# Prompt attention: a block's values products ahead of, instead of behind, the next head's max products and the transpose of the maxima

## The chip, the cores and the metric

The kernel runs on one core of a Trainium2 chip. The metric is the device time of one launch in microseconds (us). Engines are named as in the profile: PE is TensorE (PEld its weight loads), DVE is VectorE, ACT is ScalarE, POOL is GpSimd, SP is SyncE, which here only issues DMAs.

## What is computed

One layer of a streaming encoder for a prompt of 2048 frames and a running stream of 32 frames with 2048 cached ones. The change lies in the prompt's attention, a causal softmax attention with a forget term, for 8 heads of 64 channels:

```python
logits = jnp.einsum('bqhd,bkhd->bhqk', qblk, k, preferred_element_type=jnp.float32) * scale
logits = logits + cblk.swapaxes(1, 2)[..., None] - ck_t[:, :, None, :]
mask = k_pos[None, :] <= pblk[:, None]
logits = jnp.where(mask, logits, -jnp.inf)
probs = jax.nn.softmax(logits, axis=-1)
return jnp.einsum('bhqk,bkhd->bqhd', probs.astype(v.dtype), v)
```

Around it stand the input norm and projection (`front`), and behind it the attention of the running stream, the merge of the two mixers and the output projection with its norm.

## The kernel before

`rest` runs four stages one after the other on every engine: `prompt_attention`, `sample_attention`, `merge`, `output_norm`. Each stage has one function per engine, written out in order; each engine executes its own list in that order, and semaphores join the lists.

**Blocks.** `prompt_attention` goes head by head. A head has 40 steps, called blocks here and numbered 0 to 39: four groups `q` of 512 queries, and for group `q` the key blocks `kb` of 128 keys, from 0 to 4q+3. Groups begin at blocks 0, 4, 12 and 24. The last four blocks of a group lie on the diagonal and are 512, 384, 256 and 128 queries wide; all others are 512 wide.

**What PE does for a block.** Three kinds of work are interleaved in `tensor`'s inner `head`:

- S, the *scores* (`scores`, L1545, L1546, on the diagonal also a narrow mask product, L1548), for the block three ahead (`LEAD = 3`); they go to one of four banks `at_s`. The last three blocks of a head issue the scores of the next head's first three.
- U, the *max products* (`unit`, L1574, on the diagonal also L1577), for the **next** head: its logits once more, with queries as rows, so that VectorE can take row maxima. There are 40 of them, `step_units(st)` gives blocks 0, 1, 3, 4, 6, 7 ... one and blocks 2, 5, 8 ... 29 two; blocks 30 to 39 have none. They alternate between two banks `at_m`, so product u waits until the reduction of product u-2 is done.
- V, the *values* products (`values`, L1560, L1561, L1562), of this block: probabilities, split in an upper and a lower part, times values. V waits for the lower part of its block (`lo_done`).

In block 31 (`TURN`) `turn` (L1582) transposes the finished negated maxima of the next head.

**What the others do.** ACT: for every block `probs`, two exponentials of `at_s` (L1622, L1623); after those of block 32 `copy_rows` (L1629), which copies the transposed maxima and waits for `turned`; and four copies `upper` (L1606) of the previous head's output. DVE, in block st: the lower part `at_p_lo` (L1653) of block st+1, the reductions `at_piece_max` (L1660) of this block's max products, in some blocks a copy of a finished output bank (L1679), and after the last reduction three small steps (L1667, L1669, L1671) that make the negated maxima; the lower part of block 31 stands behind these. POOL, from the second head on: scaling, gating and splitting the previous head's output (L1713, L1718, L1722), started by a DMA of the reciprocal sums. SP: all loads and stores, among them `max_rows` (L1451), which brings the copied maxima into the next head's query tile; the next head's first scores wait for it. Head 7 has no max products and no transpose.

Of the kernel before, what the change touches and what calls it, by code (L numbers as in the profile page):

```python
# [1373 lines left out]
def prompt_attention(nc, held, s, g_out, lead, causal):  # L1374
    st_ = Stage()
    with ExitStack() as ctx:
# [52 lines left out]
        def step_units(st):  # L1429
            return range(min(NU, st * 4 // 3), min(NU, (st + 1) * 4 // 3))  # L1430
# [6 lines left out]
        def used(h, slots, per):  # L1437
            return per * (h // slots + (1 if h % slots else 0))
# [91 lines left out]
        def tensor(pe):  # L1530
            def scores(h, b, st):
                q, kb = steps[st]
                d = max(0, kb - 4 * q)
                keys, cols = slice(kb * P, (kb + 1) * P), slice(d * P, QW)
                asked = slice(q * QW + d * P, (q + 1) * QW)
                if st == 0:
                    if h == 1:
                        pe.wait_ge(ones_set, 4)
                    if h:
                        pe.wait_ge(main_in[b], used(h, 2, 96))  # L1540
                        pe.wait_ge(m_in[h % 3], used(h, 3, 32))
                pe.wait_ge(p_done, NS * h + st + 1)
                bank = s_bank[st % RING]
                diagonal = kb >= 4 * q
                pe.matmul(bank[:, cols], ks[:, b, keys], qs[:, b, asked], start=True, stop=False)  # L1545
                last = pe.matmul(bank[:, cols], km[h % 3][:, keys], qm[h % 3][:, asked], start=False, stop=not diagonal)  # L1546
                if diagonal:
                    last = pe.matmul(bank[:, d * P:(d + 1) * P], eye_b[:, :], mask_b[:, :], start=False, stop=True)  # L1548
                last.then_inc(s_done, 1)

            def values(h, b, st):
                q, kb = steps[st]
                d = max(0, kb - 4 * q)
                cols = slice(d * P, QW)
                if kb == 0:
                    pe.wait_ge(o_read, NQ * h + q + 1)
                pe.wait_ge(lo_done, NS * h + st + 1)
                r = st % RING
                o = o_bank[q % 2][:, cols]
                pe.matmul(o, v_hi[:, b, kb, :], p_hi[:, r, cols], start=(kb == 0), stop=False)  # L1560
                pe.matmul(o, v_hi[:, b, kb, :], p_lo[:, r, cols], start=False, stop=False)  # L1561
                pe.matmul(o, v_lo[:, b, kb, :], p_hi[:, r, cols], start=False, stop=(kb == 4 * q + 3))\  # L1562
                  .then_inc(pv_done, 1)

            def unit(h, b, u, bank):
                i, c = units[u]
                end = min((c + 1) * QW, (i + 1) * P)
                width = end - c * QW
                if u == 0:
                    pe.wait_ge(max_in[h % 3], 48 * (h // 3 + (1 if h % 3 else 0)))  # L1570
                    if h > 1:
                        pe.wait_ge(rows_done, h - 1)
                pe.wait_ge(unit_read, NU * (h - 1) + u + 1)
                last = pe.matmul(bank[:, 0:width], qm[h % 3][0:HD + 2, i * P:(i + 1) * P], km[h % 3][0:HD + 2, c * QW:end],  # L1574
                                 start=True, stop=(c < i // 4))
                if c == i // 4:
                    last = pe.matmul(bank[:, width - P:width], mask_b[:, :], eye_b[:, :], start=False, stop=True)  # L1577
                last.then_inc(unit_done, 1)

            def turn(h):  # L1580
                pe.wait_ge(split, h)
                pe.transpose(m_bank[0][0:2 * NB, 0:P], neg_max[:, :].bitcast(F32), eye[:, :]).then_inc(turned, 1)  # L1582

            def head(h, b, more=True, ahead=True):
                for st in range(NS):
                    if st + LEAD < NS:
                        scores(h, b, st + LEAD)
                    elif ahead:
                        scores(h + 1, 1 - b, st + LEAD - NS)
                    if more:  # L1590
                        for u in step_units(st):
                            unit(h + 1, 1 - b, u, m_bank[u % 2])
                        if st == TURN:
                            turn(h + 1)
                    values(h, b, st)

            for st in range(LEAD):
                scores(0, 0, st)
            for h in range(H):
                head(h, h % 2, h < H - 1, h < H - 1)  # L1600
# [958 lines left out]
```

## Time and profile before

| | us |
|---|---|
| median of 3 runs | 1993.08 (1988.78 to 1993.47) |
| the profiled execution | 1992.05 |
| its span | 1990.2 |
| prompt attention in it, PE's first scores to last values products | about 1112 to 1556 |

The page of the profile gives busy time per engine over the span. The timelines list instructions in order of start, one row each or merged (x2), with start, busy time and, in brackets, idle time ahead of them and who ended it. A matmul's row shows its whole passage through the engine (0.40 us for 512 columns), while the next may start 0.23 us after it; so PE's pace is read from the distance between starts. The same holds for DVE, where a 512-wide row is 0.68 us long and the next starts 0.60 us after it.

### The profile page before, as it was taken

To read this page: it belongs to the slowest core of one execution; us is meant where nothing else is said; L and a number is where in the kernel's file an instruction comes from. 1 tells how busy PE (TensorE), PEld (TensorE's weight loads), DVE (VectorE), ACT (ScalarE), POOL (GpSimd) and SP (SyncE) were. 2 spreads that over 40 slices of the span, in tenths; PEclk is the share of its full clock that TensorE was granted. 3 is DMA by queue.
4 is the path that set the end of the run, shared out by engine and by line. 5 is a ranking of instruction groups with operands and counts; after the bars stand their busy time and mean duration, and the time that the engine had idled before them with its cause. 6 is when DMAs were issued, how large, how long until landed. Compare 5 with 4: busy or idle time off the path is not lost. (4 is left out here: it accounts for less than half of the span.)

```text
span 1990.2 us, 28779 instructions
## 1 busy us (share of the span) xinstructions
PE 1890.5 (95%) x10726; PEld 1729.3 (87%) x10726; DVE 1315.6 (66%) x2115; ACT 846.9 (43%) x1529; POOL 262.2 (13%) x177
## 2 busy tenths in 40 slices
PE   2899998999999999999999899999999899999998
PEld 2899998999999999999999777777777699998886
DVE  7687988855464555544556588899987644555654
ACT  4354545544343334433323576666667710111100
POOL 4000201000020100000000202333223530000111
PEclk9899999999999999999999899999999999999999
DMA  5489898878889886879897815666544598664441
GB/s 181 164 288 331 278 313 299 279 255 270 298 272 312 307 264 223 284 242 327 256 307 238 199 32 105 128 128 123 123 100 133 170 339 273 209 210 150 144 141 69
DMA packets 272750, 435.99 MB, mean 219 GB/s; under 512 B 63236, under 2 KB 139156, under 8 KB 268476
## 3 DMA queue, kind: packets, MB, share of 16 engines
q1 hardware_dynamic: 272612, 434.16, 69.7%
q8 instruction: 86, 1.41, 0.3%
q14 instruction: 52, 0.43, 0.1%
HBM read 285.18 MB, written 148.78 MB: 218 GB/s over the span
## 5 line engine op out<-in xcount | busy, mean ns | idle before, releaser
L750 ACT ACTIVATE fr_wq<-fr_raw 128x512 fp32r<-128x512 f32 x288 | 177.9, 625 | 202.2 <-PE fr_d L617 136.8
L1653 DVE TENSOR_TENSOR at_p_lo<-at_p,at_p_hi 128x512 fp32r<-128x512 f32 (+1 forms) x320 | 228.3, 722 | 42.6 <-ACT at_p_hi L1623 42.0
L1622 ACT ACTIVATE at_p<-at_s 128x512 f32<-128x512 f32 (+1 forms) x320 | 170.6, 533 | 113.3 <-PE at_s L1546 66.7
L615 PE MATMUL fr_a<-fr_xh,fr_wq 128*128 128x348 f32 x576 | 187.7, 326 | 18.9 <-ACT fr_p L846 17.1
L615 PE MATMUL fr_b<-fr_xh,fr_wq 128*128 128x348 f32 x576 | 189.1, 328 | 16.6 <-DVE fr_u L1161 14.7
L1001 DVE TENSOR_TENSOR fr_wq<-fr_raw,fr_wq 128x512 fp32r<-128x512 f32 x288 | 192.6, 683 | 9.4 <-ACT fr_wq L750 5.7
L615 PE MATMUL fr_c<-fr_xh,fr_wq 128*128 128x348 f32 x576 | 186.8, 324 | 2.5 <-DMA fr_wq<-w_mixed 2.5
L616 PE MATMUL fr_a<-fr_xl,fr_wq 128*128 128x348 f32 x576 | 187.0, 325 | 0.0
L617 PE MATMUL fr_b<-fr_xh,fr_wq 128*128 128x348 f32 x576 | 186.5, 324 | 0.0
L617 PE MATMUL fr_a<-fr_xh,fr_wq 128*128 128x348 f32 x576 | 186.4, 324 | 0.0
L616 PE MATMUL fr_b<-fr_xl,fr_wq 128*128 128x348 f32 x576 | 186.1, 323 | 0.0
L616 PE MATMUL fr_c<-fr_xl,fr_wq 128*128 128x348 f32 x576 | 185.3, 322 | 0.0
L617 PE MATMUL fr_c<-fr_xh,fr_wq 128*128 128x348 f32 x576 | 184.9, 321 | 0.0
L1660 DVE TENSOR_REDUCE at_piece_max<-at_m 128x1 f32<-128x512 f32 (+2 forms) x280 | 162.5, 600 | 13.7 <-PE at_m L1577 8.0
L1623 ACT ACTIVATE at_p_hi<-at_s 128x512 fp32r<-128x512 f32 (+1 forms) x320 | 169.6, 530 | 0.0
L1155 DVE TENSOR_TENSOR fr_res<-fr_c,fr_u 128x348 f32<-128x348 f32 x72 | 37.3, 518 | 178.2 <-PE fr_c L617 178.0
L1560 PE MATMUL at_o<-at_p_hi,at_main 128*128 128x512 f32 (+1 forms) x320 | 130.9, 409 | 3.8 <-DVE at_p_lo L1653 3.8
L615 PEld LDWEIGHTS fr_b<-fr_xh,fr_wq 128*128 128x128 f32 x576 | 109.3, 190 | 20.8 <-issue 18.0
L615 PEld LDWEIGHTS fr_a<-fr_xh,fr_wq 128*128 128x128 f32 x576 | 109.3, 190 | 19.5 <-issue 19.4
L1545 PE MATMUL at_s<-at_main 128*128 128x512 f32 (+1 forms) x320 | 118.4, 370 | 5.1 <-ACTq L1611 5.1
L1546 PE MATMUL at_s<-at_qm,at_km 68*128 68x512 f32 (+1 forms) x320 | 117.9, 368 | 0.0
L1561 PE MATMUL at_o<-at_p_lo,at_main 128*128 128x512 f32 (+1 forms) x320 | 117.3, 367 | 0.0
(313 smaller groups left out, 4614.4 us busy)
## 6 DMA issues: line engine op xcount, KB each, us to landing
fr_wq<-w_mixed SPq DMA_DIRECT2D x192, 512.0 KB, 5.7
fr_raw<-w_tiles SPq DMA_DIRECT2D x96, 512.0 KB, 5.6
w_mixed<-fr_wq SPq DMA_DIRECT2D x96, 512.0 KB, 4.6
mg_gates<-merge_gates SPq DMA_DIRECT2D x40, 416.0 KB, 4.5
fr_raw<-w_tiles SPq DMA_DIRECT2D x48, 256.0 KB, 5.4
merge_gates<-fr_res SPq DMA_DIRECT2D x32, 348.0 KB, 6.7
mixed<-mg_mixed SPq DMA_DIRECT2D x40, 208.0 KB, 3.7
ln_h<-h_rows SPq DMA_DIRECT2D x16, 512.0 KB, 3.5
```

The costliest lines, as they stand in the source:

```text
L615: pe.matmul(to, wh[:, idx, k, :], xh[:, idx, k, :], start=first, stop=False, skip_group_check=skip)
L616: pe.matmul(to, wh[:, idx, k, :], xl[:, idx, k, :], start=False, stop=False, skip_group_check=skip)
L617: last = pe.matmul(to, wl[:, idx, k, :], xh[:, idx, k, :], start=False, stop=end, skip_group_check=skip)
L750: act.activation(wh[:, idx], operand(i, idx), ACT.Copy).then_inc(w_hi[idx], 1)
L1001: dve.tensor_tensor(wl[:, idx], operand(i, idx), wh[:, idx].bitcast(F32), ALU.subtract).then_inc(w_lo[idx], 1)
L1545: pe.matmul(bank[:, cols], ks[:, b, keys], qs[:, b, asked], start=True, stop=False)
L1546: last = pe.matmul(bank[:, cols], km[h % 3][:, keys], qm[h % 3][:, asked], start=False, stop=not diagonal)
L1560: pe.matmul(o, v_hi[:, b, kb, :], p_hi[:, r, cols], start=(kb == 0), stop=False)
L1622: act.activation(p[:, r, cols], s_bank[r][:, cols], ACT.Exp, scale=SCALE)
L1623: act.activation(p_hi[:, r, cols], s_bank[r][:, cols], ACT.Exp, scale=SCALE).then_inc(p_done, 1)
L1653: dve.tensor_tensor(p_lo[:, r, cols], p[:, r, cols], p_hi[:, r, cols].bitcast(F32), ALU.subtract)\
L1660: dve.tensor_reduce(piece_max[:, i, c:c + 1], bank[:, 0:width], AX_X, ALU.max)\
```

## The change

In the inner `head` of `tensor`, the call of `values` for a block moves from behind the block's max products and the transpose to ahead of them. Before, PE's order in a block is S, U, (transpose), V; after, it is S, V, U, (transpose). No instruction is added, removed or altered, and no wait is; the lists of DVE, ACT, POOL and SP are the same.

```diff
                         scores(h, b, st + LEAD)
                     elif ahead:
                         scores(h + 1, 1 - b, st + LEAD - NS)
+                    values(h, b, st)
                     if more:
                         for u in step_units(st):
                             unit(h + 1, 1 - b, u, m_bank[u % 2])
                         if st == TURN:
                             turn(h + 1)
-                    values(h, b, st)
```

PE's list in block 5 of the first head (`at_s` scores, `at_m` max products, `at_o` values products):

```order
 L1546 MATMUL at_s<-at_qm_52,at_km_50 128x512
 L1548 MATMUL at_s<-at_mask_b,at_eye_b 128x128
+L1560 MATMUL at_o<-at_p_hi,at_main 128x512
+L1561 MATMUL at_o<-at_p_lo,at_main 128x512
+L1562 MATMUL at_o<-at_p_hi,at_main 128x512
 L1574 MATMUL at_m<-at_km_51,at_qm_53 128x512
 L1574 MATMUL at_m<-at_km_51,at_qm_53 128x256
 L1577 MATMUL at_m<-at_eye_b,at_mask_b 128x128
-L1560 MATMUL at_o<-at_p_hi,at_main 128x512
-L1561 MATMUL at_o<-at_p_lo,at_main 128x512
-L1562 MATMUL at_o<-at_p_hi,at_main 128x512
 L1545 MATMUL at_s<-at_main 128x384
```

The two max products of the block, with the mask product of the second, now follow the three values products.

PE's list in block 31 of the first head, with the scores of block 34 ahead of it and of block 35 behind:

```order
 L1545 MATMUL at_s<-at_main 128x512
 L1546 MATMUL at_s<-at_qm_52,at_km_50 128x512
+L1560 MATMUL at_o<-at_p_hi,at_main 128x512
+L1561 MATMUL at_o<-at_p_lo,at_main 128x512
+L1562 MATMUL at_o<-at_p_hi,at_main 128x512
 L1582 MATMUL at_m<-at_eye,at_neg_max 32x128
-L1560 MATMUL at_o<-at_p_hi,at_main 128x512
-L1561 MATMUL at_o<-at_p_lo,at_main 128x512
-L1562 MATMUL at_o<-at_p_hi,at_main 128x512
 L1545 MATMUL at_s<-at_main 128x512
 L1546 MATMUL at_s<-at_qm_52,at_km_50 128x512
```

The transpose of the maxima now follows the values products of block 31.

## Rows read from the trace of the kernel before

**Rows 1.** The page, part 1: busy time, share of the span, instructions.

```profile
PE 1890.5 (95%) x10726; PEld 1729.3 (87%) x10726; DVE 1315.6 (66%) x2115; ACT 846.9 (43%) x1529; POOL 262.2 (13%) x177
```

**Rows 2.** Stretches: length, busy of PE, PEld, DVE, ACT, POOL, granted clock, DMA.

```profile
1175.00:1238.00 63.00, 60.98 (x308) 46.52 (x307) 57.22 (x100) 44.05 (x95) 17.18 (x12) 1.00 0.56 107
```

**Rows 3.** Waits of PE's weight loads, 1112 to 1556: us, times, longest.

```profile
PEld at_m L1574 <- DVE at_piece_max L1660: 23.7, 39, 1.0
PEld at_o L1560 <- DVE at_p_lo L1653: 7.6, 15, 0.7
```

**Rows 4.** DVE's timeline, blocks 1 to 10 of a head: start, busy, [idle].

```profile
1286.40 0.42 DVE L1660 TENSOR_REDUCE at_piece_max<-at_m 128x1 f32<-128x256 f32 x1 [0.79 <-PE at_m L1577]
...
1291.68 1.02 DVE L1660 TENSOR_REDUCE at_piece_max<-at_m 128x1 f32<-128x512 f32 x2 [0.24 <-PE at_m L1574]
...
1293.21 0.68 DVE L1653 TENSOR_TENSOR at_p_lo<-at_p,at_p_hi 128x512 fp32r<-128x512 f32 x1
...
1295.95 1.28 DVE L1660 TENSOR_REDUCE at_piece_max<-at_m 128x1 f32<-128x512 f32 x2
...
1298.91 0.69 DVE L1660 TENSOR_REDUCE at_piece_max<-at_m 128x1 f32<-128x512 f32 x1 [0.22 <-PE at_m L1574]
```

**Rows 5.** PE's timeline in the same head, blocks 6 to 8.

```profile
1293.13 0.40 PE L1560 MATMUL at_o<-at_p_hi,at_main 128*128 128x512 f32 x1
...
1293.84 0.28 PE L1545 MATMUL at_s<-at_main 128*128 128x256 f32 x1
...
1294.12 0.42 PE L1574 MATMUL at_m<-at_km,at_qm 66*128 66x384 f32 x1
...
1294.42 0.48 PE L1560 MATMUL at_o<-at_p_hi,at_main 128*128 128x512 f32 x1
```

**Rows 6.** DVE's timeline in the head before it, blocks 18 to 36.

```profile
1254.24 0.67 DVE L1653 TENSOR_TENSOR at_p_lo<-at_p,at_p_hi 128x512 fp32r<-128x512 f32 x1
...
1257.10 0.87 DVE L1660 TENSOR_REDUCE at_piece_max<-at_m 128x1 f32<-128x512 f32 x2
...
1264.17 1.78 DVE L1653 TENSOR_TENSOR at_p_lo<-at_p,at_p_hi 128x512 fp32r<-128x512 f32 x1
...
1268.73 0.70 DVE L1653 TENSOR_TENSOR at_p_lo<-at_p,at_p_hi 128x512 fp32r<-128x512 f32 x1
...
1271.76 1.27 DVE L1660 TENSOR_REDUCE at_piece_max<-at_m 128x1 f32<-128x512 f32 x2
...
1274.47 1.29 DVE L1653 TENSOR_TENSOR at_p_lo<-at_p,at_p_hi 128x512 fp32r<-128x512 f32 x2
1276.18 0.69 DVE L1653 TENSOR_TENSOR at_p_lo<-at_p,at_p_hi 128x512 fp32r<-128x512 f32 x1 [0.43 <-ACT at_p_hi L1623]
...
1279.58 1.73 DVE L1653 TENSOR_TENSOR at_p_lo<-at_p,at_p_hi 128x512 fp32r<-128x512 f32 x3 [0.78 <-ACT at_p_hi L1623]
```

**Rows 7.** PE's timeline in that head, blocks 27 to 36.

```profile
1268.40 0.50 PE L1574 MATMUL at_m<-at_km,at_qm 66*128 66x512 f32 x1
...
1274.61 0.28 PE L1582 MATMUL at_m<-at_eye,at_neg_max 128*32 128x128 f32 x1 [0.23 <-DVE at_neg_max L1671]
1275.21 0.50 PE L1560 MATMUL at_o<-at_p_hi,at_main 128*128 128x512 f32 x1 [0.32 <-DVE at_p_lo L1653]
...
1276.02 0.40 PE L1545 MATMUL at_s<-at_main 128*128 128x512 f32 x1
...
1277.69 0.47 PE L1560 MATMUL at_o<-at_p_hi,at_main 128*128 128x512 f32 x1
...
1280.92 0.49 PE L1560 MATMUL at_o<-at_p_hi,at_main 128*128 128x512 f32 x1
```

**Rows 8.** ACT's timeline behind the transpose, same head.

```profile
1274.93 0.27 ACT L1629 ACTIVATE at_neg_rows<-at_m 32x128 f32<-32x128 f32 x1 [2.27 <-PE at_m L1582]
```

**Rows 9.** DMAs of the copied maxima, from issue to landing.

```profile
DMA to landing us min/median/max: 1.8/1.8/5.2
```

**Rows 10.** POOL's timeline, one of its splits.

```profile
1264.11 1.29 POOL L1722 TENSOR_TENSOR at_y_lo<-at_y,at_y_hi 64x512 fp32r<-64x512 f32 x1 [2.55 <-ACT at_y_hi L1606]
```

## The prediction

> **What bounds the kernel now.** First the page: PE is busy 95% of the span, so time is gained or lost where PE waits or is slowed [rows 1]. The change touches only prompt attention, 444 us of the span. The table by stretch, for one head's 63 us, shows the special thing about this stage: DVE is busy 57.22 us beside PE's 60.98 [rows 2]. Two engines are near their limit, and the question is which one sets the pace where. The granted clock there is 1.00, the 2.4 GHz level [rows 2], and PE's longest waits, 1.0 us [rows 3], did not lower it; the waits forecast below are shorter, so there is no term for the clock.
>
> The waits of PE's weight loads name the couplings: 23.7 us in 39 waits for a reduction before a max product, 7.6 us in 15 for a lower part before values products [rows 3]. The max products stall because the two banks `at_m` are full, that is because DVE is behind. DVE's timeline says where. Early in a head DVE has short idle times that end with a max product: 0.79 us in block 1, 0.24 in block 5, 0.22 in block 10 [rows 4]. From block 11 until the lower part of block 31 its timeline has no idle row at all, in six of the seven heads with max products; head 0, where POOL does nothing, has three of 0.24 to 0.36. So a head has three parts: blocks 0 to 10, where DVE runs beside PE and waits for it now and then; blocks 11 to 31, where DVE sets the pace; and blocks 31 to 39, where PE and ACT do.
>
> **The change, part by part.** It adds and removes nothing on any engine. No DMA moves and no queue is passed; SP's list stays. In a cycle S, U, V, S, U, V a swap of U and V only shifts U against the rest: the V waits for its lower part earlier by one U, and the U (with the transpose) comes later by one V. PE's sum of work is the same, since every group begins with a 128-column weight load of the same kind and ends as before; that costs nothing. What changes are these two slacks.
>
> *Blocks 0 to 10.* A wide V takes 1293.84 - 1293.13 = 0.71 us [rows 5]. Where DVE already waited for a max product, it gets it a V later. In block 5 it waited until 1291.68 [rows 4]; now until 0.71 later. Everything behind on DVE shifts: the lower part of block 7 from 1293.21 [rows 4] to 1293.92. Its values can start 0.74 us after the start of a lower part (1274.47 [rows 6] to 1275.21 [rows 7], where PE waited for exactly that), so at 1294.66. Before, those values started at 1294.42; now they stand ahead of the max product, whose 0.30 us (1294.12 to 1294.42) fall away in front of them, so PE is there at 1294.12 [rows 5] and waits 0.54 us. The pair of max products of block 8 is then later by 0.54 plus a V of 0.71, 1.25 in all, and DVE, which took them at 1295.95 without slack [rows 4], follows. In block 10 the V is only 256 wide, and some of it comes back. I take DVE to be **1.15 us** late when it enters its saturated part; bounds 0.2 (only the narrow V of block 10 behind its 0.22 us idle) and 1.5.
>
> *Blocks 11 to 31.* DVE sets the pace, so this part keeps its length and passes the 1.15 on. It grows where DVE now has to wait. In block 29 the pair was taken at 1271.76 [rows 6]. Counted from the release at 1268.40 in block 27 [rows 7]: product 0.34, S 0.47, PE at 1269.21; the lower part of block 28 began at 1268.73 [rows 6], ready at 1269.47, a wait of 0.26; V 0.70, U 0.24, S 0.47, V 0.70, and the next product starts at 1271.58, ready 0.40 later at 1271.98: DVE idles 0.22. The same count from the lower part at 1254.24 [rows 6] gives the values of block 19 at 1254.98, the pair of block 20 ready at 1257.32 instead of taken at 1257.10 [rows 6], again 0.22. Together **0.45 us**; bounds 0 and 1.0, as other blocks had slacks of 0.5 us or more.
>
> One thing could shorten this part. A lower part that began at 1264.17 took 1.78 us instead of 0.68, beside a POOL split that began at 1264.11 [rows 6, 10]. The Trainium skill, page SBUF — State Buffer, section "SBUF: two separate sides", has it that a DVE operation with two SBUF inputs and a GpSimd operation that reads SBUF exclude each other for a whole instruction. The trace agrees with it. By that rule a shift of lower parts against POOL's work changes the length of the part either way; by the rows alone POOL's work is started by DVE's inversion of the sums and ACT's copies, which shift along. I give it no term.
>
> *The transpose.* Before, it ran at 1274.61, in the time in which PE waited anyway for the lower part of block 31, whose values started at 1275.21; the next S came at 1276.02, 0.81 later [rows 7]. Now V goes first, at 1275.21 plus the shift, and the transpose 0.81 after it. It costs PE some 0.1 us that were hidden (bounds 0 and its 0.28). ACT's copy of the maxima, at 1274.93 after 2.27 us of idling [rows 8], came 0.32 after the transpose and 0.28 before those values; now it comes 0.81 + 0.32 = 1.13 after them, 1.41 us later. Behind it in ACT's list stand all exponentials from block 33 on. The lower part of block 33 began at 1276.18, as soon as ACT was ready [rows 6], hence values ready at 1276.92, used at 1277.69 [rows 7]: slack 0.77. Late by 1.41, against values later by 0.1, PE waits 1.41 - 0.77 - 0.1 = 0.54. The lower part of block 36 began at 1279.58 [rows 6], ready at 1280.32, used at 1280.92 [rows 7]: slack 0.60, and PE waits another 1.41 - 0.60 - 0.64 = 0.17. Sum **0.8 us**; bounds 0.1 and 1.4. The DMA of the maxima, 1.8 us to landing [rows 9], is wanted by the next head's first scores only some 6 us after the values of block 31: still hidden by them.
>
> *Sum.* Heads 1 to 6: 1.15 + 0.45 + 0.8 = 2.4 us each, 14.4. Head 0, where DVE is not saturated: PE's own lateness of 0.54 and the transpose's 0.8, 1.3 us. Head 7 has neither. 15.7 us on the profiled execution's 1992.05 is 2007.8; that execution lies 1.0 under the median. I say **2008**. The bounds give 7 x 0.3 = 2 us, and 7 x 3.9 = 27 us.
>
> **Rivals.**
> *Only the transpose costs* (chance 0.20): the early slacks are larger than two points show, since DVE catches up in narrow blocks, and the saturated part starts where it did. Then 7 x 0.8 = 5.6 us, 1998. For it: PE really has spare time in blocks 11 to 30. Against: DVE has none.
> *Faster* (0.12): the mechanism is the waits for reductions in front of max products. A second product of a block waits for a reduction that stands behind a lower part; with V ahead of it, it comes 0.71 us later in PE's time, which covers most of those 39 waits of 0.6 us on average. If PE and not DVE sets the length of blocks 11 to 30, the kernel gains up to 23.7 us; half of it, as some now waits in front of V instead, gives 1980. It decides from the point where DVE has idle time between two of those waits. Against it stands the timeline without idle rows.
> *Values wait in most blocks* (0.08): V has lost a U of slack everywhere and DVE is late, so the waits of rows 3's second line (7.6 us) multiply: 0.3 us in eight more blocks of a head, 2.4 x 7 = 17 us on top, 2025.
> *No effect* (0.04): a mere rotation of the cycle, 1993.
>
> **How the numbers follow.** The forecast, 1999 to 2017, has 0.56. A measurement of this kernel can tell some 0.3%, 6 us, from no change, so "same" is 1987 to 1999. Slower: 0.56 + 0.08 + 0.03 of the first rival = 0.67; same: 0.17 + 0.04 = 0.21; faster: 0.12. The range runs from 1990, which takes in the first rival and no effect, to 2019; the faster case and most of the 2025 case lie outside, 0.2 together.
>
> **What would show it.** In the changed kernel's DVE timeline: idle of about 0.9 us ahead of the reductions of block 5, and again in blocks 8 to 12; in PE's weight loads fewer and shorter waits ahead of max products than 23.7 us, but waits for the lower part far above 7.6 us, among them block 7, 33 and 36; ACT idle before the copy of the maxima about 3.5 us instead of 2.27; the distance from head to head 2.4 us longer. Wrong would be: the distance unchanged or shorter although DVE's idle grew (then PE was the bound), or a DVE timeline that is still without idle in blocks 5 to 12.

## The result and the profile after

| | before | after |
|---|---|---|
| median | 1991.01 us (4 runs, 1988.78 to 1993.47) | 2008.51 us (4 runs, 2005.49 to 2009.32) |
| ratio | | 1.0082 (95% interval 1.0064 to 1.01) |
| span of the profiled execution | 1990.2 us | 2007.5 us |

The changed kernel is 17.5 us slower by the medians. The page's first part, answering [rows 1]: the counts of instructions are the same, and DVE, ACT and POOL are busy as long as before, within 2.5 us. PE shows 9.9 us more without one matmul more: the first product of a values group, whose row is 0.40 us long at the median before, has 0.47 now, as in the rows below that follow a wait.

```profile
PE 1900.4 (95%) x10726; PEld 1727.5 (86%) x10726; DVE 1317.3 (66%) x2115; ACT 846.7 (42%) x1529; POOL 264.7 (13%) x177
```

The table by stretch, one head of the changed kernel, same columns as [rows 2]. The clock is still 1.00, so the clock has no part in it, and both engines have a smaller busy share than before (PE 56.54 of 60, DVE 52.05): the time went into waiting.

```profile
1174.00:1234.00 60.00, 56.54 (x276) 41.65 (x276) 52.05 (x89) 39.78 (x88) 17.66 (x12) 1.00 0.59 112
```

The waits of PE's weight loads in prompt attention, as in [rows 3], have changed their kind. The waits for a reduction ahead of a max product (23.7 us in 39) are gone to the last one, and so are those for the negated maxima ahead of the transpose (3.9 us in 6); those for a lower part ahead of values products have gone from 7.6 us in 15 to 48.3 us in 92. A further 7.6 us in 15 ahead of values products has no releaser in the profile, against 0.9 us in one before. Together these waits were 36.1 us and are 55.9 us, 19.8 more, beside 18.0 us by which prompt attention grew.

```profile
PEld at_o L1560 <- DVE at_p_lo L1653: 48.3, 92, 1.5
```

DVE's timeline in blocks 5 to 10 of the head that [rows 4] showed (its block 0 values start at 1293.01 now, at 1284.76 before).

```profile
1301.10 1.02 DVE L1660 TENSOR_REDUCE at_piece_max<-at_m 128x1 f32<-128x512 f32 x2 [0.70 <-PE at_m L1574]
...
1302.64 0.68 DVE L1653 TENSOR_TENSOR at_p_lo<-at_p,at_p_hi 128x512 fp32r<-128x512 f32 x1
...
1305.91 1.29 DVE L1660 TENSOR_REDUCE at_piece_max<-at_m 128x1 f32<-128x512 f32 x2 [0.26 <-PE at_m L1574]
...
1308.55 0.69 DVE L1660 TENSOR_REDUCE at_piece_max<-at_m 128x1 f32<-128x512 f32 x1
```

DVE idles 0.70 us in block 5 instead of 0.24 and again 0.26 in block 8, where it had no idle row. Its reduction of block 10 starts 15.54 us after the values of block 0, before 14.15; 0.17 of this is that the values of block 0 themselves now come ahead of their max product, which leaves 1.2 us of lateness. PE's timeline shows the reverse side, the values of block 7 (answering [rows 5]).

```profile
1302.80 0.23 PE L1548 MATMUL at_s<-at_mask_b,at_eye_b 128*128 128x128 bf16 x1
1303.37 0.50 PE L1560 MATMUL at_o<-at_p_hi,at_main 128*128 128x512 f32 x1 [0.33 <-DVE at_p_lo L1653]
```

They start 0.73 us after the start of the lower part of block 7 at 1302.64, and 0.57 after the product ahead of them, where 0.04 is usual behind that narrow mask product.

The end of the max products and the transpose, in the head of [rows 6 to 8]: DVE, PE, then ACT.

```profile
1278.40 1.68 DVE L1653 TENSOR_TENSOR at_p_lo<-at_p,at_p_hi 128x512 fp32r<-128x512 f32 x1
...
1281.57 0.17 DVE L1669 TENSOR_SCALAR at_neg_max<-at_row_max 128x16 fp32r<-128x16 f32 x1
...
1284.97 0.69 DVE L1653 TENSOR_TENSOR at_p_lo<-at_p,at_p_hi 128x512 fp32r<-128x512 f32 x1 [1.82 <-ACT at_p_hi L1623]
...
1288.36 1.93 DVE L1653 TENSOR_TENSOR at_p_lo<-at_p,at_p_hi 128x512 fp32r<-128x512 f32 x4 [0.78 <-ACT at_p_hi L1623]
```

```profile
1282.61 0.50 PE L1560 MATMUL at_o<-at_p_hi,at_main 128*128 128x512 f32 x1 [1.06 <-DVE at_p_lo L1653]
...
1283.40 0.27 PE L1582 MATMUL at_m<-at_eye,at_neg_max 128*32 128x128 f32 x1
...
1285.72 0.50 PE L1560 MATMUL at_o<-at_p_hi,at_main 128*128 128x512 f32 x1 [0.33 <-DVE at_p_lo L1653]
...
1289.34 0.50 PE L1560 MATMUL at_o<-at_p_hi,at_main 128*128 128x512 f32 x1 [0.18 <-DVE at_p_lo L1653]
```

```profile
1283.71 0.27 ACT L1629 ACTIVATE at_neg_rows<-at_m 32x128 f32<-32x128 f32 x1 [4.37 <-PE at_m L1582]
```

The transpose waits for nothing any more, but the copy behind it has ACT idle for 4.37 us, and the lower part of block 33 waits 1.82 us for ACT. The values of blocks 31, 33 and 36 all wait.

Where in a head the time is lost can be read off the starts of the values products. The table gives, from the two timelines of PE, how much later a block's values start, counted from those of block 0 of the same head, in the changed kernel than before, in us; "next" is the next head's block 0, and so the head's whole growth. It is some 0.18 below block 36, because the values of that block 0 now come ahead of their max product too.

| head | block 7 | 11 | 16 | 27 | 29 | 31 | 32 | 33 | 36 | next |
|---|---|---|---|---|---|---|---|---|---|---|
| 0 | 1.14 | 1.02 | 1.37 | 1.48 | 1.52 | 2.75 | 2.83 | 3.37 | 3.40 | 3.21 |
| 2 | 0.68 | 0.56 | 1.57 | 0.44 | 0.57 | 1.73 | 1.83 | 2.36 | 2.75 | 2.58 |
| 4 | 0.67 | 0.56 | 0.88 | 0.16 | 0.28 | 1.42 | 1.52 | 2.05 | 2.43 | 2.28 |

The seven heads grow by 3.21, 2.78, 2.58, 2.22, 2.28, 2.35 and 2.55 us, 18.0 in all; head 7, whose instructions are not touched, stays within 0.05. The span grew by 17.3 us, so all that lies outside prompt attention is 0.7 us shorter: the whole loss lies in the seven heads.

### The profile page after: what moved, and what is told of

Same layout as the page of the kernel before. It is cut to its first block and busy times, and to the rows that moved or that the text cites. A ratio compares the mean times of both kernels' runs of the same rounds, so it can differ in the third digit from the quotient of the medians.

```text
span 2007.5 us, 28779 instructions
## 1 busy us (share of the span) xinstructions
PE 1900.4 (95%) x10726; PEld 1727.5 (86%) x10726; DVE 1317.3 (66%) x2115; ACT 846.7 (42%) x1529; POOL 264.7 (13%) x177
## 3 DMA queue, kind: packets, MB, share of 16 engines
q8 instruction: 86, 1.41, 0.3%
## 5 line engine op out<-in xcount | busy, mean ns | idle before, releaser
L615 PE MATMUL fr_a<-fr_xh,fr_wq 128*128 128x348 f32 x576 | 187.7, 326 | 18.9 <-ACT fr_p L846 17.1
L615 PE MATMUL fr_b<-fr_xh,fr_wq 128*128 128x348 f32 x576 | 189.5, 329 | 16.6 <-DVE fr_u L1161 14.8
L1660 DVE TENSOR_REDUCE at_piece_max<-at_m 128x1 f32<-128x512 f32 (+2 forms) x280 | 163.3, 603 | 22.9 <-PE at_m L1577 11.3
L1545 PE MATMUL at_s<-at_main 128*128 128x512 f32 (+1 forms) x320 | 126.8, 396 | 4.9 <-ACTq L1611 4.9
```

Source lines behind the costliest of these rows:

```text
L615: pe.matmul(to, wh[:, idx, k, :], xh[:, idx, k, :], start=first, stop=False, skip_group_check=skip)
L1660: dve.tensor_reduce(piece_max[:, i, c:c + 1], bank[:, 0:width], AX_X, ALU.max)\
```

## The experiments

All times are medians beside the kernel before on the same chips (1991.05 to 1991.26 us).

**Which half of the change.** The transpose alone behind the values of its block, and the max products alone:

```diff
                         for u in step_units(st):
                             unit(h + 1, 1 - b, u, m_bank[u % 2])
-                        if st == TURN:
-                            turn(h + 1)
                     values(h, b, st)
+                    if more and st == TURN:
+                        turn(h + 1)
```

> Only the transpose of block 31 moves behind the values products; the max products stay ahead of them. Theory (each of three parts of a head costs something): the transpose's part alone, 0.1 us of PE plus waits ahead of the values of blocks 33 and 36, some 0.8 to 1.0 us in each of seven heads, 6 to 7 us above the kernel before. Rival (only the later reductions cost, ACT has room behind the copy): equal to the kernel before.

Measured: 1997.43 us, ratio 1.0038 (1.0023 to 1.0053), 6.4 us more. In its trace the values of block 33 are late by 0.53 to 0.55 us more than those before them, in every head, and those of block 36 by 0.34 to 0.39 in heads 1 to 6 and by nothing in head 0. Up to block 31 heads 2 to 6 are not late at all; heads 0 and 1 are, by 0.3 us.

```diff
+                    if more and st == TURN:
+                        turn(h + 1)
+                    values(h, b, st)
                     if more:
                         for u in step_units(st):
                             unit(h + 1, 1 - b, u, m_bank[u % 2])
-                        if st == TURN:
-                            turn(h + 1)
-                    values(h, b, st)
```

> Only the max products move behind the values products; the transpose of block 31 stays ahead of them. Theory: the rest of the change, 17.5 minus 6 to 7, so 10 to 12 us above the kernel before. Rival (the transpose explains it all, VectorE catches up): equal to the kernel before.

Measured: 2000.69 us, ratio 1.0053 (1.0038 to 1.0068), 9.6 us more. The rival that the transpose explains everything falls. The two halves add to 16.0 us, the whole is 17.5; the intervals of the ratios, 3 us either way, cover the difference. In the traces the seven heads grow by 6.7 and 10.9 us, 17.5 together, against 18.0.

**Where in the head.** The max products behind the values in some of the blocks:

```diff
+                    behind = st < 11
+                    if behind:
+                        values(h, b, st)
                     if more:
                         for u in step_units(st):
                             unit(h + 1, 1 - b, u, m_bank[u % 2])
                         if st == TURN:
                             turn(h + 1)
-                    values(h, b, st)
+                    if not behind:
+                        values(h, b, st)
```

> The max products stand behind the values products in blocks 0 to 10 only. Theory (VectorE starts its saturated part 1.15 us late and passes that on to the values of block 31): 1.15 us in six heads and up to 1 in head 0, 6 to 8 us above the kernel before. Rival (the values of the later blocks wait, the early ones are made good): within 2 us of the kernel before.

Measured: 1997.26 us, ratio 1.0037 (1.0023 to 1.0051), 6.2 us more. In head 4 the values of block 11 start 1.41 us late, and those of block 31 are still 1.29 late: the lateness from the first eleven blocks is carried through twenty blocks whose order is that of before, and not made good. That is what the forecast assumed. In the other heads from 1 to 6 it is 0.86 to 1.79 at block 31. By the trace the seven heads grow by 8.6 us, 1.2 of it in head 0; the interval of the ratio reaches from 4.6 to 10.2 us.

With `behind = 11 <= st < 30` instead:

> The max products stand behind the values products in blocks 11 to 29 only. Theory: 0.45 us a head, 3 us above the kernel before. Rival (the first wait for a later max product costs a values product wherever it falls, so the start of the saturated part shifts here as well): 6 us or more.

Measured: 1992.36 us, ratio 1.0011 (0.9999 to 1.0022), 1.3 us more. In its trace head 0 grows by 1.13 us and head 4 by 0.76, the others by -0.22 to 0.13; the mean of heads 1 to 6 is 0.08, where the theory had 0.45. The rival of a fixed price wherever the order changes falls.

**DVE held up beside POOL.** POOL's scaling and gating take 8 columns instead of 512, and its split becomes a memset, once in the kernel before and once in the changed one.

```diff
-            pool.tensor_tensor(at, at, rcp_all[:, q * QW:(q + 1) * QW], ALU.mult).then_inc(y_scaled, 1)
+            pool.tensor_tensor(at[:, 0:8], at[:, 0:8], rcp_all[:, q * QW:q * QW + 8], ALU.mult).then_inc(y_scaled, 1)
...
-            pool.tensor_tensor(at, at, zb[:, b, q * QW:(q + 1) * QW], ALU.mult).then_inc(y_gated, 1)
+            pool.tensor_tensor(at[:, 0:8], at[:, 0:8], zb[:, b, q * QW:q * QW + 8], ALU.mult).then_inc(y_gated, 1)
...
-            pool.tensor_tensor(y_lo[:, q, :], y[0:HD, b, q * QW:(q + 1) * QW], y_hi[:, q, :].bitcast(F32),
-                               ALU.subtract).then_inc(yl_done, 1)
+            pool.memset(y_lo[:, q, :].bitcast(F32), 0.0).then_inc(yl_done, 1)
```

> The kernel before, with POOL's work in prompt attention nearly left out: scaling and gating take 8 columns instead of 512, and the lower part of the output is a memset. Theory (VectorE sets the pace of blocks 11 to 31 because its lower parts are held up beside POOL): six heads shrink to head 0's length, 3.4 us each, 20 us less than the kernel before.

> The changed kernel with the same work of POOL left out. Theory (the cost lies in VectorE's slacks in blocks 0 to 10 and in the transpose, not in collisions with POOL): the difference to the kernel before with this work left out stays, 2 to 3.2 us a head, as head 0 (3.2 us longer) has no POOL work: 16 to 22 us. Rival (with room on VectorE, values ahead of max products save the waits for a bank): less than that other kernel.

Measured: 1958.97 us with the order of before (32.2 us less than the kernel before, ratio 0.9834, 0.9801 to 0.9867) and 1977.9 us with the changed order (ratio 0.9925, 0.9897 to 0.9954). The first says how much POOL's work costs here: heads 1 to 6 are 3.6 to 4.2 us shorter each, and head 7, which the theory had left out, 3.7. (Head 0, where POOL does nothing, was 4 us longer in this trace; the last section comes back to it.) The longest lower part falls from the 1.78 us of [rows 6] to 0.73. The view of the lower parts, the kernel with little POOL work and the order of before; columns are minimum, median and maximum in ns, then first and last start:

```profile
L1653 DVE TENSOR_TENSOR at_p_lo<-at_p,at_p_hi x320: 227/679/725, 1116.3 to 1533.0; 128x512 fp32r<-128x512 f32 x128, 128x256 fp32r<-128x256 f32 x32
```

The difference of the two orders is 18.9 us, as large as with POOL's work; in the two traces heads 1 to 6 grow by 2.84 to 3.10 us each, more than the 2.22 to 2.78 of the full kernel. DVE's timeline has idle rows in blocks 16, 21 and 22 of these heads now, in both orders, as it had in head 0 alone before. So the cost of the new order doesn't come from collisions, and the rival that it pays as soon as VectorE has room falls with it: here VectorE has room, and the new order still loses. The waits for lower parts in the changed order are half of those above, but still the largest kind:

```profile
PEld at_o L1560 <- DVE at_p_lo L1653: 22.3, 49, 1.1
```

**Making the lower part earlier.** If the values wait because their lower part stands behind reductions, a lower part made a block earlier must cure it.

```diff
-                    if st + 1 < NS:
-                        low(h, st + 1)
+                    if st + 2 < NS:
+                        low(h, st + 2)
                     elif more or not b:
-                        low(h + 1, 0)
+                        low(h + 1, st + 2 - NS)
...
             low(0, 0)
+            low(0, 1)
```

> The changed kernel, and VectorE makes the lower part two blocks ahead instead of one. Theory (the values products now wait for lower parts that stand behind reductions): the waits of weight loads for lower parts, 48 us in the trace, mostly go in blocks 0 to 31, the waits for a bank come back in part, and the time falls by 8 to 14 us. Rival (VectorE's sum of work sets the time, whatever its order): no change from the changed kernel.

> The kernel before, and VectorE makes the lower part two blocks ahead instead of one. Theory: PE's waits here are for banks behind reductions, and reductions come later by a lower part, so little is won in blocks 0 to 29; the wait ahead of the values of block 31 (0.3 to 0.5 us a head) goes: 0 to 4 us less. Rival (an earlier lower part is worth as much here as with the values first): 8 us less or more.

Measured: with the changed order 1992.36 us, ratio to the kernel before 0.9994 (0.9981 to 1.0007), so 16.2 us less than the changed kernel, more than the 8 to 14 expected; with the order of before 1992.05 us, ratio 1.0006 (0.9989 to 1.0023), no change. The same edit is worth 16 us in one order and nothing in the other. Its waits of weight loads with the changed order:

```profile
PEld at_m L1574 <- DVE at_piece_max L1660: 20.5, 49, 0.9
...
PEld at_o L1560 <- DVE at_p_lo L1653: 10.1, 25, 0.7
```

They are nearly those of [rows 3]. With the lower part two blocks ahead, the two orders are 0.3 us apart: the order of max products and values no longer matters here.

**The copy behind the transpose.** In the changed kernel, ACT's `copy_rows` stands behind the exponentials of block 34 instead of 32.

```diff
-                    if h < H - 1 and st == TURN + 1:
+                    if h < H - 1 and st == TURN + 3:
```

> The changed kernel, and ScalarE's copy of the transposed maxima stands behind the exponentials of block 34 instead of 32, so that those of blocks 33 and 34 no longer wait for the transpose. Theory (the transpose's part of the cost is ScalarE's late exponentials): the waits ahead of the values of blocks 33 and 36 go, 0.9 us in each of seven heads, 6 us less than the changed kernel. Rival (the copy of the maxima is also on a path of its own, to the next head's first scores): as much comes back there, no change.

Measured: 2001.72 us, ratio to the kernel before 1.0064 (1.005 to 1.0078), 6.8 us less than the changed kernel. In its trace the values of blocks 33 to 39 are as late as those of block 32, 1.9 us in head 4 instead of up to 2.47. The copy's own wait, from the waits of ACT in prompt attention, falls from 29.7 us in seven to:

```profile
ACT at_neg_rows L1629 <- PE at_m L1582: 6.9, 7, 1.0
```

Both cures together, the lower part two blocks ahead and the copy behind block 34, in the changed order:

> The changed kernel with the lower part two blocks ahead and with the copy behind the exponentials of block 34. Theory (the two costs are apart and add): 6 us less than with the lower part alone, which ran as fast as the kernel before, so 4 to 7 us below the kernel before. Rival (VectorE's sum of work rules the head): equal to the kernel before.

Measured: 1986.08 us (11 runs), ratio to the kernel before 0.9978 (0.9969 to 0.9987), 5.2 us less than the kernel before. It is the fastest version with the full computation in this study. And with the transpose one block later still:

```diff
-        TURN = 31
+        TURN = 32
...
-                    if h < H - 1 and st == TURN + 3:
+                    if h < H - 1 and st == TURN + 2:
```

> As the one with the lower part two blocks ahead, and the transpose stands behind the values of block 32, the copy behind the exponentials of block 34. Theory: TensorE no longer waits 0.9 us for the negated maxima ahead of the transpose, another 0.5 us a head, 7 to 10 us below the kernel before. Rival (the maxima's DMA then comes too late for the next head's first scores): a new wait there, at or above the kernel before.

Measured: 1989.1 us (11 runs), ratio 0.9994 (0.9985 to 1.0003): not the 7 to 10 us expected. The wait for the negated maxima is gone, but no wait for the maxima's DMA appears, so the rival isn't it either; a longer one, for a lower part, stands ahead of the values of block 32. PE's weight loads in that kernel:

```profile
1275.48 0.19 PEld L1560 LDWEIGHTS at_o<-at_p_hi,at_main 128*128 128x128 f32 x1 [1.02 <-DVE at_p_lo L1653]
1276.06 0.10 PEld L1582 LDWEIGHTS at_m<-at_eye,at_neg_max 128*32 128x32 f32 x1
```

The same values wait in the kernel with the transpose in block 31 too, behind the wait of the transpose:

```profile
1274.05 0.19 PEld L1560 LDWEIGHTS at_o<-at_p_hi,at_main 128*128 128x128 f32 x1 [0.29 <-DVE at_p_lo L1653]
```

From the values of block 31 to those of block 32 both kernels take 1.9 us in heads 1 to 6. So the wait ahead of the transpose covered a wait for the lower part of block 32, and nothing was to be won by taking it away. What is lost with the later transpose lies behind it: ACT idles 11.3 us in seven waits ahead of the copy, against 2.1 in six, and the values of block 36 come 0.3 us later after those of block 32 in each of heads 1 to 6. That is 1.9 us of the 3.0 between the medians; the other 1.1 us is not explained, and the two profiled executions are only 1.5 us apart.

## Why the prediction was right, point by point

*The time*: 2008.0 forecast, 2008.51 measured. Part of the closeness is luck. The growth was 17.5 us against 15 forecast from the median shown, which the fourth run of before lowered by 2 us; the growth in the trace was 18.0 us against a sum of 15.7; and in heads 1 to 6 two errors nearly cancel: by the traces of the two halves of the change, the max products cost 1.4 us a head where 1.6 was forecast, and the transpose 1.0 where 0.8 was.

*Blocks 0 to 10*, forecast 1.15 us of lateness of DVE by way of a max product later in block 5, a wait of 0.54 ahead of the values of block 7 and the pair of block 8. All three stand in the trace, with 0.57 - 0.04 = 0.53 us ahead of the values of block 7, and 1.2 us of lateness at block 10. Idle in block 5 was 0.70, not the 0.9 named. The run with only these blocks changed shows that it is carried to block 31: there the values of heads 1 to 6 are late by a mean of 1.40 us, and these heads grow by 7.4 us in the trace, forecast 6.9.

*Blocks 11 to 31*, forecast 0.45, and 1.6 us of lateness at the values of block 31. Measured in heads 1 to 6 there: 1.90, 1.73, 1.38, 1.42, 1.52, 1.48, a mean of 1.57. The sum is right, the way only in part. The 0.45 was two idle times of DVE of 0.22 us, in blocks 20 and 29. Neither is there: in heads 1 to 6 of the changed kernel DVE has no idle row from block 11 to the lower part of block 31, and with only blocks 11 to 29 changed these heads grew by 0.08 us on average. In blocks 17 to 29 PE made up most of its own lateness (0.16 us in block 27 of head 4), since it no longer waits for banks; the lateness lay in DVE's list and came out in blocks 30 and 31, where 1.14 to 1.17 us are added in each of these heads. The two max products of block 29 say why: before, the first of them starts 0.51 us ahead of the values of that block, now 0.70 behind their start, 1.2 us later, and the lower part of block 31 stands behind their reductions. And a collision with POOL moved: before, one of the three small steps on the maxima (L1669) was held up, and took 1.01 us at the median of its seven runs; now it takes 0.17, and the lower part of block 30 takes 1.68 instead. The view of that step in the kernel before, minimum, median and maximum in ns:

```profile
L1669 DVE TENSOR_SCALAR at_neg_max<-at_row_max x7: 174/1010/1020, 1160.4 to 1500.9; 128x16 fp32r<-128x16 f32 x7
```

The Trainium skill, page SBUF — State Buffer, section "SBUF: two separate sides", lets a VectorE operation be held up by GpSimd if it has two SBUF inputs and the GpSimd operation reads SBUF, or if it runs in a two-port mode. The 0.73 us maximum of the lower parts, which have two such inputs, with little POOL work agrees with that. The small step has one SBUF input, so by the page it would have had to be in a two-port mode; no run here shows its mode, but with little POOL work it took 0.17 us in every head.

*The transpose*, forecast 0.8 us: 0.1 hidden work, 0.54 ahead of block 33, 0.17 ahead of block 36. Measured 0.10, 0.53 and 0.36, 1.0 in all, and 6.4 us for it alone. The third term was mis-sized by a reading. It counted the lower part of block 36 as ready 0.74 us after its start at 1279.58. But a POOL split was already running beside that lower part in the kernel before, as in the changed one; the lower part took 0.92 us before and 0.93 after, and in the changed kernel PE's values follow 0.98 us after its start (1288.36 to 1289.34). With 0.98 the slack is 0.36 us instead of 0.60, and the wait comes out as 1.41 - 0.36 - 0.64 = 0.41. The split before, then after:

```profile
1278.66 1.28 POOL L1722 TENSOR_TENSOR at_y_lo<-at_y,at_y_hi 64x512 fp32r<-64x512 f32 x1 [4.35 <-ACT at_y_hi L1606]
```

```profile
1287.45 1.28 POOL L1722 TENSOR_TENSOR at_y_lo<-at_y,at_y_hi 64x512 fp32r<-64x512 f32 x1 [6.24 <-ACT at_y_hi L1606]
```

The two kernels with little POOL work bear this out: between them this step is 0.12 to 0.14 us in heads 1 to 6, where 0.17 was forecast. In head 0, where POOL does nothing, it is 0.01 at most in either pair. ACT's idle ahead of the copy was forecast at about 3.5 us and was 4.37; the wait ahead of block 33 did not grow with it.

*Head 0*, forecast 1.3 us, grew by 3.21. What failed is its condition, "where DVE is not saturated", under which only PE's own lateness was counted. In head 0 the lateness at block 29 is 1.52, and blocks 30 and 31 add 1.2 more, as in the other heads: the reductions of block 29 come 1.2 us later against its values there too. That step was left out for head 0. And a saturated DVE is not what the cost needs: with little POOL work heads 1 to 6 are no more saturated than head 0, and lose 2.84 to 3.10 us each. Heads 1 to 6 gave 14.8 us where 14.4 was forecast, head 0 another 1.9 beyond its 1.3.

*The rivals.* That only the transpose costs was refuted by moving the max products alone (9.6 us). The faster case had its mechanism right: the waits for reductions are gone altogether. But V pays for what U no longer does, and the point from which it was to decide, room on VectorE, was wrong: with POOL's work left out the new order loses 18.9 us all the same. The rival of values waiting in most blocks had the right kind of wait, but not its extent or its price: 92 waits in seven heads of 40 blocks, a third of them, half a microsecond each. Most of this came in place of the old waits and not on top, so there were no 17 us beyond the forecast. As a description of the waits it should have been part of the forecast.

## What to carry to other kernels

A swap of two groups in a periodic order changes no sum of work; it takes the length of the one group from the slack of the other. So list, for both groups, who waits for them and what they wait for, and count the slack in the partner engine's list: here values had gained the shorter distance to a lower part that stood behind reductions, and made reductions later for an engine that was already idle for them. Where such a swap costs, moving the producer one step earlier in its own list (here one lower part) can give all of it back, as it did here; and an engine's in-order copy that waits for a rare event belongs behind work that is ready, not in front of it.

## What the runs showed of the hardware

The busy time of VectorE includes time in which it is held up: lower parts of one shape took 0.68 us alone and up to 1.78 beside POOL. The held-up ones follow one pattern. In the timelines of the two kernels 64 lower parts 512 wide have a row of their own that is clearly longer than 0.68 us; each of them had started 0.06 to 1.12 us after an operation of POOL, and each ended 0.54 to 0.56 us behind the end of that operation, as if its work had begun only when POOL was done. With POOL's reads nearly gone the seven later heads of prompt attention became 3.6 to 4.2 us shorter each, 27 us of the 32 by which the kernel became shorter, where 20 had been expected. Another 3.7 us are gone behind prompt attention: from the last values products to the end the trace has 430.1 us instead of 433.8, and no trace with POOL's full work has less than 431.8. DVE, which looked saturated for twenty blocks, was held up for part of them.

In the profiled execution of that kernel the clock at the start of prompt attention was low for longer than before, which lengthens head 0 by 4 us in its trace and is no effect of the edit: the changed kernel with the same edit has 0.78 in the first stretch below, and its head 0 is as long as that of the changed kernel within 0.1 us. The stretch table of its first microseconds, with the granted clock as the third number from the end; the next 15 us have 0.84, and from 1140 on it is 1.00:

```profile
1112.00:1125.00 13.00, 11.34 (x36) 8.59 (x37) 4.34 (x9) 6.28 (x14) 7.60 (x6) 0.53 1.01 235
```

The kernel before had 0.69 in this stretch, a mean over time at the two levels, 1.2 and 2.4 GHz. In both, PE had waited some 5 us for ACT's queue right ahead of it, at the start of the second half of the kernel; why the low level lasted longer in one is open.
